# First three column tiles multiplied ahead of their norm; conv behind all gate units, A and B products behind conv

## The diff under test

Tiles 0, 1 and 2 are multiplied as x times gain only (`u_cols`, on VectorE for tiles 0 and 1, on ScalarE for tile 2). Their C times v product goes to a buffer `raw` and is multiplied by the square of the reciprocal root, `Rq`, in `cv_scale`. The normed `hT` of these tiles, which gate and B units read, is written afterwards over the unnormed one. x has four column buffers in place of three; the first weight chunk is loaded at once, in two halves. The fourth B unit moves ahead of the convolution, which comes behind all gate units; the first transpose of its input stands inside that B unit. The A chunks and then the B chunks of the attention's matrices follow the convolution, with one LayerNorm group between them; the groups 1 to 3 are transposed in steps 2, 5 and 7 of the loop, and groups 2 and 3 are normed on ScalarE. w_q gets a place of its own and is loaded once K and V are made. Loads of the FFN's weights are dealt out anew over the steps.

```diff
@@ buffers
+        Rb = [buf("Rb%d" % i, [128, QW], F32, off) for i, off in enumerate((41472, 43136, 201216))]
+        Rq = [buf("Rq%d" % i, [128, QW], F32, off) for i, off in enumerate((124416, 74752, 202880))]
-        xTs = [buf("xTs%d" % i, [128, 8, QW], F32, o) for i, o in enumerate((61440, 77824, 91136))]
+        xTs = [buf("xTs%d" % i, [128, 8, QW], F32, o) for i, o in enumerate((61440, 77824, 91136, 126976))]
-        zp = buf("zp", [128, NG, TW], BF16, 126976)
-        wo = buf("wo", [128, 8, D], BF16, 126976)
+        zp = buf("zp", [128, NG, TW], BF16, 0)
+        wqT = buf("wqT", [128, 8, D], BF16, 126976)
-        zc = buf("zc", [128, P, 512], BF16, 143616)
+        zc = buf("zc", [128, P, 512], BF16, 16640)
+        wo = buf("wo", [128, 8, D], BF16, 143616)
+        raw = buf("raw", [128, 4, QW], F32, 184864)
-        wqT = buf("wqT", [128, 8, D], BF16, 77824)
@@ orders
-        CVO = [(0, 0), (0, 1), (0, 2), (1, 0), (1, 1), (1, 2), (0, 3), (1, 3)]
+        CVO = [(0, 0), (0, 1), (1, 0), (1, 1), (0, 2), (0, 3), (1, 2), (1, 3)]
-        RAFTER = {(0, 2): 1, (0, 3): 2, (2, 1): 3, (3, 1): 4, (4, 1): 5}
+        RAFTER = {(0, 0): 0, (1, 1): 1, (2, 0): 2, (2, 1): 3, (3, 1): 4, (4, 1): 5}
+        NU = 3
+        HO = order([0, 1, 3, 2, 4, NQ])
+        def normed(t, kc):
+            return d_h, 8 * (HO[t] - 1) + kc + 1
+        NSTEP = {2: 1, 5: 2, 7: 3}
-        PO += [("conv", k) for k in range(8)] + [("b", 3, 0), ("b", 3, 1)] + [("A", dc) for dc in range(8)]
+        PO += [("conv", k) for k in range(8)] + [("A", dc) for dc in range(8)] + [("B", rc) for rc in range(8)]
@@ TensorE
+                    if t < 2:
+                        q.wait_ge(d_u, 8 * t + kc + 1)
+                    elif t < NU:
+                        q.wait_ge(a_u, kc + 1)
+                    else:
+                        q.wait_ge(*normed(t, kc))
...
-            R(0)
...
-            z_t(0)
             z_t(1)
             for k in range(8):
                 conv(k)
                 if k + 2 < 8:
                     z_t(k + 2)
-            b_unit(3)
             for dc in range(8):
-                if dc == 1:
-                    n_t(0, 0)
-                    n_t(0, 1)
                 a_mm(dc)
-            n_t(1, 0)
-            n_t(1, 1)
+            n_t(0, 0)
+            n_t(0, 1)
+            for rc in range(8):
+                b_mm(rc)
             for s in range(19):
+                if s == 2:
+                    outproj(s)
...
-                if s in (1, 2):
-                    for rc in range(4 * (s - 1), 4 * s):
-                        b_mm(rc)
@@ ScalarE
+            def u_cols(t, k):
+                k0, k1 = pieces(t)[k]
+                q.wait_ge(l_xT[t % 4][k], 16 * (t // 4 + 1))
+                q.wait_ge(l_sm, 16)
+                for kc in range(k0, k1):
+                    e.activation(out=hT[:, kc, t * QW:(t + 1) * QW], in_=xTs[t % 4][:, kc, :], func=AF.Copy,
+                                 scale=sm[:, SM_GX + kc:SM_GX + kc + 1]).then_inc(a_u, 1)
+            for dc in (0, 1, 2, 3, 4, 6, 7):
                 am(dc)
-            silu(1)
+            bm(0)
+            silu(0, (0, 1))
+            bm(2)
+            silu(0, (2, 3))
+            bm(4)
+            bm(6)
@@ VectorE
+            def u_cols(t, k):
+                k0, k1 = pieces(t)[k]
+                q.wait_ge(l_xT[t % 4][k], 16 * (t // 4 + 1))
+                q.wait_ge(l_sm, 16)
+                for kc in range(k0, k1):
+                    e.tensor_scalar(out=hT[:, kc, t * QW:(t + 1) * QW], in0=xTs[t % 4][:, kc, :],
+                                    scalar1=sm[:, SM_GX + kc:SM_GX + kc + 1], scalar2=None, op0=MUL).then_inc(d_u, 1)
             def h_cols(t, k0, k1):
...
+                if t < NU:
+                    q.wait_ge(p_cv, 2 * CI[(t, 3)])
+            def cv_scale(t, c):
+                u = CI[(t, c)]
+                o = 2 * TW + t * QW
+                q.wait_ge(d_cv, u)
+                q.wait_ge(a_q, t + 1)
+                tt(cvx[:, c, o:o + QW], raw[:, u % 4, :], Rq[t][:, :], MUL).then_inc(d_sc, 1)
             stats(0)
...
             norm(0)
-            b_mul(3, 1)
             stats(1)
+            bm(1)
+            bm(3)
             nbias(1)
             norm(1)
...
+            bm(5)
+            bm(7)
@@ loads
+            e.dma_start(out=winc[:, 0, 0:4], in_=winc_d[:, 0, 0:4]).then_inc(l_wc[0], 16)
+            e.dma_start(out=winc[:, 0, 4:8], in_=winc_d[:, 0, 4:8]).then_inc(l_wc0b, 16)
             q.wait_ge(l_xT[0][2], 16)
-            load_c(0)
             load_c(1)
+            q.wait_ge(l_xT[1][2], 16)
             load_c(2)
-            q.wait_ge(l_xT[1][2], 16)
             load_c(3)
...
-            q.wait_ge(p_conv, 3)
+            q.wait_ge(p_kv, 16)
             e.dma_start(out=wqT[:], in_=wq_d).then_inc(l_wq, 16)
...
-            q.wait_ge(l_wc[1], 16)
+            q.wait_ge(l_xT[0][3], 16)
             columns(1)
+            q.wait_ge(l_wc[2], 16)
             columns(2)
-            for t in range(3, NQ + 1):
-                q.wait_ge(d_h, 8 * (t - 2))
+            columns(3)
+            for t in range(4, NQ + 1):
+                q.wait_ge(*normed(t - 4, 7))
                 columns(t)
```

More of the change, by code:

```diff
@@ L179, in sem @@
             return stack.enter_context(nc.semaphore(name))
-        l_xT = [[sem("l_xT%d_%d" % (i, k)) for k in range(5)] for i in range(3)]
+        l_xT = [[sem("l_xT%d_%d" % (i, k)) for k in range(5)] for i in range(4)]
         l_wc = [sem("l_wc%d" % c) for c in range(4)]
+        l_wc0b = sem("l_wc0b")
         l_wg = [sem("l_wg%d" % k) for k in range(4)]
@@ L185, in build_program @@
         l_wk, l_wv, l_wq, l_wo, l_wout = sem("l_wk"), sem("l_wv"), sem("l_wq"), sem("l_wo"), sem("l_wout")
-        l_gu = [sem("l_gu%d" % j) for j in range(NJ)]
+        l_gu = [sem("l_gu%d" % j) for j in range(NJ // 2)]
         l_wd = [sem("l_wd%d" % j) for j in range(NJ // 2)]
@@ L242, in build_program @@
         OUTO, RS, TO, DXO = [], [], [("R", q) for q in range(6)], []
-        TO += [("z", k) for k in range(8)] + [("n", 0, 0), ("n", 0, 1), ("n", 1, 0), ("n", 1, 1)]
+        TO += [("z", k) for k in range(8)] + [("n", 0, 0), ("n", 0, 1)]
+        NSTEP = {2: 1, 5: 2, 7: 3}
         for s in STEPS:
@@ L431, in t8, with phases @@
                 return i
+            def phases(s0, s1):
+                for t in range((s0 * TW + HT) // QW, (s1 * TW - 1) // QW + 1):
+                    q.wait_ge(*normed(t, 7))
             def R(t):
@@ L677, in pe_program @@
                     t3(s - 5)
-                if s < NB:
+                if s < NB and s != 2:
                     outproj(s)
-                else:
+                elif s >= NB:
                     gu(0, s - NB)
[L682 to L685, removed]
-                    for rc in range(4 * (s - 1), 4 * s):
-                        b_mm(rc)
+                if s in NSTEP:
+                    n_t(NSTEP[s], 0)
+                    n_t(NSTEP[s], 1)
                 if 0 <= s - 3 < NB:
@@ L768, in tap, with norm, silu @@
                              scale=sm[:, SM_CAW + c:SM_CAW + c + 1]).then_inc(a_cat, 1)
-            def silu(n):
-                for c in range(4):
+            def norm(n):
+                q.wait_ge(d_nb, n + 1)
+                for r in range(4 * n, 4 * n + 4):
+                    e.activation(out=zc[:, r, :], in_=zc[:, r, :], func=AF.Identity, scale=lns[:, 128 + r:129 + r],
+                                 bias=lns[:, 144 + r:145 + r]).then_inc(a_ln, 1)
+            def silu(n, cs=range(4)):
+                for c in cs:
                     q.wait_ge(p_nt, 2 * n + c // 2 + 1)
@@ L840, in act_program @@
             square(0)
+            cv_ev(0, 0)
             rstd_cols(0)
-            cv_ev(0, 0)
+            square(1, (0, 1))
             cv_ev(0, 1)
-            square(1)
+            square(1, (2, 3, 4))
+            cv_ev(1, 0)
+            cv_ev(1, 1)
             rstd_cols(1)
             cv_ev(0, 2)
-            cv_ev(1, 0)
-            square(2, (0, 1))
-            cv_ev(1, 1)
+            for k in (0, 1):
+                u_cols(2, k)
+                square(2, (k,))
+            cv_ev(0, 3)
+            u_cols(2, 2)
             square(2, (2,))
             cv_ev(1, 2)
-            square(2, (3, 4))
-            cv_ev(0, 3)
-            rstd_cols(2)
+            for k in (3, 4):
+                u_cols(2, k)
+                square(2, (k,))
             cv_ev(1, 3)
             square(3)
[L857 to L866, removed]
+            cv_ev(2, 0)
+            rstd_cols(2)
+            cv_ev(2, 1)
+            rstd_cols(3)
+            cv_ev(2, 2)
+            cv_ev(2, 3)
+            cv_ev(3, 0)
+            square(4, (0, 1))
+            cv_ev(3, 1)
+            square(4, (2, 3))
+            rstd_cols(4)
+            cv_ev(3, 2)
+            square(5, (0, 1))
+            cv_ev(3, 3)
+            square(5, (2, 3))
+            cv_ev(4, 0)
+            cv_ev(4, 1)
+            rstd_cols(5)
```

(130 more changed lines are left out.)

137 lines of the change are left out of this document (74 added, 63 removed).

## The computation

```python
def parallel_conv_mixer(h, ...):             # h = rmsnorm(x, mix_pre_g)
    u = h @ w_mix_in                         # 1024 -> 2560 columns
    b_a, c_a, v_a, glu_v, glu_g = split(u)   # 512 each
    y_a = b_a * causal_dwconv(c_a * v_a, conv_a_w)         # 3 taps
    z = glu_v * sigmoid(glu_g)
    z = causal_dwconv(z, conv_b_w) + conv_b_b              # 31 taps
    y_b = silu(layernorm(z, ln_b_g, ln_b_b))
    return concatenate([y_a, y_b]) @ w_mix_out

x = x + rmsnorm(parallel_conv_mixer(...), mix_post_g)
x = x + rmsnorm(cross_attention(rmsnorm(x, xa_pre_g), mem_n), xa_post_g)  # 4 heads, 256 memory rows
x = x + rmsnorm(swiglu_ffn(rmsnorm(x, ffn_pre_g)), ffn_post_g)            # hidden 2816
```

## Baseline

| | |
|---|---|
| median time | 911.8 us |
| profiled execution, its own time | 913.33 us |
| its span on the slowest core | 911.8 us |

### Profiler output for the unedited kernel

How to read it: one execution, slowest core, us unless ns; L and a number is a source line. 1 busy time by engine, 2 the same in 40 slices (tenths; PEclk the granted TensorE clock), 3 DMA queues, 4 the chain that set the end, 5 groups by cost and what they waited for, 6 DMA issues and landing times.

```text
span 911.8 us, 12832 instructions; the slowest of 8 cores (902.4 to 911.8 us)
## 1 busy us (share of the span) xinstructions
PE 852.0 (93%) x4531; PEld 419.8 (46%) x4604; DVE 411.8 (45%) x535; ACT 297.8 (33%) x534; POOL 121.9 (13%) x236
## 2 busy tenths in 40 slices
PE   3688999998688999999999999999999999999996
PEld 1344454485334444444444444444444444444443
DVE  3567666847556787776422222233222322222122
ACT  2344312142555665555623301123011331111100
POOL 0046000001122432223110000000000000000000
PEclk9799999998989999999999999999999999999999
DMA  7939541009944445564998013010121101210011
GB/s 149 275 105 160 97 68 28 12 14 173 217 116 130 124 134 141 140 142 94 182 203 208 24 70 107 33 47 24 47 95 67 46 24 46 78 62 1 1 47 69
DMA packets 25471, 86.59 MB, mean 95 GB/s; under 512 B 4768, under 2 KB 6720, under 8 KB 24640
## 3 DMA queue, kind: packets, MB, share of 16 engines
q0 software_dynamic: 6912, 33.82, 23.2%
q1 hardware_dynamic: 18496, 51.94, 16.3%
HBM read 102.75 MB, written 16.81 MB: 131 GB/s over the span
## 4 chain that ended last, share of the span: by engine, by line
PE 80%; DMA 5%; DVE 4%; issue 4%; ACT 4%; POOL 3%; SPq 0%; ACTq 0%; DVEq 0%; POOLq 0%
PE pp L423 78%; PE pp L430 2%; DMA wqT<-w_qT 2%; DMA xTs<-xT 2%; DVE hT L936 1%; DMA winc<-w_inc 1%; POOL st L1237 1%; ACT junk L785 1%; ACT pb L828 1%; DVE mx L1201 1%; DVE tm L939 1%; POOL acc L1249 0%; ACT h2T L810 0%; DVE acc L939 0%; DVE zc L1030 0%
## 5 line engine op out<-in xcount | busy, mean ns | idle before, releaser
L423 PE MATMUL pp<-h3a,wgu 128*128 128x512 bf16 x689 | 152.8, 379 | 0.8
L423 PE MATMUL pp<-h3b,wgu 128*128 128x512 bf16 x690 | 151.9, 379 | 0.7
L423 PE MATMUL pp<-wd,actb 128*128 128x512 bf16 x688 | 151.4, 379 | 0.8
L939 DVE TENSOR_TENSOR actb<-pp,sg 128x512 bf16<-128x512 f32 x88 | 60.8, 691 | 200.2 <-PE pp L423 199.9
L939 DVE TENSOR_TENSOR tm<-pp,G 128x1024 f32<-128x1024 f32 x48 | 58.7, 1224 | 137.6 <-ACT sgb L785 122.5
L838 ACT ACTIVATE sg<-pp 128x512 f32<-128x512 f32 x88 | 52.5, 597 | 199.3 <-PE pp L423 194.9
L423 PEld LDWEIGHTS pp<-h3b,wgu 128*128 128x128 bf16 x704 | 68.8, 98 | 82.3
L423 PEld LDWEIGHTS pp<-wd,actb 128*128 128x128 bf16 x704 | 68.7, 98 | 82.4
L423 PEld LDWEIGHTS pp<-h3a,wgu 128*128 128x128 bf16 x704 | 68.5, 98 | 80.9
L1232 POOL TENSOR_SCALAR st<-st 128x1 f32<-128x1 f32 x80 | 19.2, 240 | 563.6 <-ACT sgb L785 238.5
L423 PE MATMUL pp<-hT,winc 128*128 128x416 bf16 x320 | 62.2, 353 | 9.1 <-DVE hT L936 8.8
(11 more groups left out here) (115 smaller groups left out, 841.7 us busy)
## 6 DMA issues: line engine op xcount, KB each, us to landing
xr<-x SPq DMA_DIRECT2D x36, 512.0 KB, 5.5
wgu<-w_gu POOLq DMA_DIRECT2D x22, 512.0 KB, 5.5
out<-xr SPq DMA_DIRECT2D x16, 512.0 KB, 2.6
xTs<-xT SPq DMA_DIRECT2D x17, 416.0 KB, 7.3
wd<-w_dn POOLq DMA_DIRECT2D x11, 512.0 KB, 17.2
xs<-x SPq DMA_DIRECT2D x8, 512.0 KB, 6.9
x<-xr SPq DMA_DIRECT2D x8, 512.0 KB, 2.6
x<-xs SPq DMA_DIRECT2D x8, 512.0 KB, 5.9
```

The costliest lines, as they stand in the source:

```text
L423: return e.matmul(out, lhsT=lhsT, rhs=rhs, start=k == 0, stop=k == n - 1)
L939: return e.tensor_tensor(out=out, in0=in0, in1=in1, op=op)
```

## On the chip

New time over old: 1.0224, so slower.

The changed kernel takes 933.1 us against 912.35 for the one before: the ratio is 1.0224, with a 95% interval of 1.0201 to 1.0248. It is slower by 21 us. (The ratios leave out executions disturbed on one die; where one experiment's median includes them, its time is given from its ratio.)

A forecast was written before the change was run, and what follows sets the result against it. TensorE was taken to set the end, busy 99 of every 100 us from 300 us on, so gains lay earlier: 911.8 - 11 - 1.8 - 14 = 885 us, given as 886 with a microsecond for the new order; range 877 to 899.

The forecast's parts named there:

- 11 us won in the column stage: Column stage, ending at 97.5 us: multiplying tiles 0 to 2 ahead of their norm was to win 11 us.
- two norm chains: Column stage: two of the chains from load to norm that tiles pay before their matmuls were to go.
- 12 to 16 us of added VectorE work: Column stage: 12 scalings of 0.59 us, 16 gain passes and deferred norms, on an engine busy 56 us of 97.5.
- VectorE becomes the pace: Rival: in-order VectorE takes back the column stage's gain, B evictions queue at 8 us cost; about 902 us, no separate chance.
- First product near 10 us: Start of the column stage: the first matmul was expected near 10 us.
- 14 us won behind the convolution: From convolution to full pipeline: less idle time and low clock with A and B products back to back; 14 us won.
- 18 us behind the convolution: Behind the convolution: the first output product was to start about 18 us after it.
- the pipeline was to be full: Attention loop: pipeline full some 50 us after the convolution, against 69 before without the moved unit.
- 5 us for the transposes and norms pushed into later steps: Later loop steps: a cost of 5 us for transposes and norms, already subtracted in the 14 us won.
- 1.8 us at the start of the convolution: First convolution chunk: its 1.8 us wait for a transpose eviction was to be covered.

## Afterwards

### Why the prediction was wrong

The forecast was 886 us (877 to 899); measured were 933.1, on the other side. It counted 11 us won in the column stage, 1.8 at the convolution's start and 14 behind it.

**The main cause.** The column stage, the first 97 us in which the five column tiles are normed and multiplied, ends 13.1 us later, and with this stage alone put back as it was the kernel took 919.0 us instead of 933.1. The second loss lies behind the convolution: with the LayerNorm groups moved ahead of the loop the kernel took 921.5. The column stage is late for the most part (9.1 of the 13.1 us) because work of tiles 3 and 4 was moved back in the engines' in-order queues, one or two units each, to make room for the deferred norms. The norm of tile 4 stood behind a product that TensorE had yet to make, and its squares stood behind an eviction (ScalarE's copy of a product out of PSUM) of tile 3. With nothing but VectorE's queue reordered, and every pass kept, the kernel took 924.4 us; with the load and squares of tile 4 early as well, 923.1, and the stage then ended at 100.5 us on the average of the cores instead of 109.6 (96.5 before the change). The Trainium skill, PSUM — Partial Sum Buffer, section Engine vs sequencer instructions, says that the queues of ScalarE, VectorE and GpSimdE are strict FIFO; the trace agrees: without the deferred norms VectorE was idle for 12.2 us although its operand for tile 4 was ready 4 us before it began.

**"11 us won in the column stage."** The step that failed took two norm chains off the path, set 12 to 16 us of added VectorE work against them and counted 11 us won, without terms that add up to it. The first part was right as far as it went: nine of the 20 C and v units were done at 52.6 us instead of 59.6. It missed that TensorE passes tiles 3 and 4 only at the pace of their sums. The sum of tile 3 came at 61.5 us on the average of the cores, against 62.9 before, and the next two followed after 22.7 and 19.2 us instead of 14.7 and 12.8. The lead was spent before tile 3: TensorE stood for 5.8 us ahead of the sum of tile 2, whose last adds came behind two deferred norm passes of 4.57 us in VectorE's queue. The queue positions of tiles 3 and 4 then made the loss.

**"VectorE becomes the pace."** That was named as the strongest way to the other side, at 902 us. It holds for a part only. VectorE was busy for 73.9 us of the longer stage instead of 55.8, so 18.1 more and not 12 to 16. But with all 24 deferred norm passes left out, 14 us of VectorE time at 0.59 us each, the kernel took 928.1 us, 5.5 less: the sum of tile 3 came 3.3 us earlier and the distances behind it were still 23.1 and 20.3 us. The diff showed the order of the queues plainly; the forecast counted what was added to a queue and not what stood ahead of what.

**"First product near 10 us."** It came at 11.7, and the second unit then waited until 24.6 us for its weights, which were loaded beside the next tile. No run took that wait alone away. With the first loads kept and the queues reordered the stage ended 4.0 us later than before the change, so in that kernel no more than about this is left for it; that is an estimate.

**"14 us won behind the convolution."** The size was off first, and then the sign. The first output product was to start 18 us behind the convolution; it took 21.8, for it waited 4.7 us for w_out, whose load was issued behind the last convolution chunk, as before, and took 20.8 us to land. Step 4 of the loop, from which on the pipeline was to be full, began 60.5 us behind the convolution, not 50, against 69.1 before without the moved B unit: 8.6 us won there and not 19. Then "5 us for the transposes and norms pushed into later steps" was the mis-sized term. Each of the two LayerNorm groups normed in the loop stretched its step from 11.85 to 17.6 us. The step behind the first of them took 13.8 us, that behind the second 13.5, so the two groups cost some 15 us where the forecast had 5. Norm, table load and silu put 7 us on ScalarE in such a step, which was then busy 15.4 of 17.6 us. With the groups moved ahead of the loop, into the time in which ScalarE and VectorE wait for the first output product, the kernel took 921.5 us, 12.4 us less. The forecast gave one figure for them and named no engine whose chain they would lengthen. (The Trainium skill, ScalarE: Activation LUTs, section What ACT_TABLE_LOAD costs, names 1283 ns for the load; the trace agrees with 1.28 us. The page adds about 1380 ns of drain to every switch of tables; here the trace differs, for the load began right behind the instruction ahead of it and the ACTIVATE behind it 0.02 us after its end.)

**"1.8 us at the start of the convolution."** Right: with its first transpose inside the B unit ahead of it, the convolution follows without a wait (1.81 us before), at 216.08 us behind the transposes of 215.64.

**What stays open.** The two losses were removed one at a time, never together. If they add, 14.3 and 12.4 us off 933.1 leave about 906 us, 6 below the kernel before; that is an estimate from two runs. Of the column stage's 13.1 us the two reorderings took back 9.1. How the remaining 4.0 divide between GpSimd's sum beside the norms, the 12 scalings and the new order of the loads was not isolated. Why the load of w_out takes 20.8 us, and what an earlier issue would give, was not tested.

### What to carry to other kernels

When work is deferred to let an engine start early, write down for each in-order queue what now stands ahead of the next tile's critical instructions, and keep those where they were; the deferred work goes behind them, not between. An early start is worth nothing if a later tile's chain ends when it did before. Work moved into a pipelined loop is priced by the step it lands in: its latency on the engine that carries the step's chain, table loads included, not by that engine's average load.

### What the runs showed of the hardware that was not expected

A norm pass of VectorE with two inputs in SBUF (128x416, f32 to bf16) took 0.64 us alone and up to 2.37 us while GpSimd added squares; four of them took 7.39 us beside GpSimd's sum and 2.33 without. The kernel before shows it too, where nothing had been made of it:

```profile
66.62 2.34 DVE L936 SCALAR_TENSOR_TENSOR hT<-xTs,sm,Rb 128x416 bf16<-128x416 f32 x4 [3.01 <-ACT Rb L736]
69.38 5.71 DVE L936 SCALAR_TENSOR_TENSOR hT<-xTs,sm,Rb 128x416 bf16<-128x416 f32 x4
```

So the overlap of the two engines gave back most of what an early sum of tile 4 would have gained: with its load and squares early, that sum came only 0.9 us earlier. In that run the matmuls that wait for the four passes start 2.25 us apart, and GpSimd's adds took 2.12 to 2.17 us each: about one pass came through for each add. The Trainium skill, GPSIMD Engine Reference, section Specifications, says that GpSimd shares its SBUF interfaces with VectorE and contends with instructions that have two SBUF inputs; the trace agrees, and the size of it is measured here.

A wait costs more than its length. TensorE stood for 7.35 us ahead of the sum of tile 4; the sum then took 1.73 us where the one before took 0.86, and the 34 matmuls behind it 7.46 us, where 32 take 5.79 at the full clock:

```profile
80.00:88.00 8.00, 0.89 (x2) 0.56 (x3) 8.00 (x7) 1.77 (x3) 7.57 (x6) 0.78 0.48 139
88.00:97.00 9.00, 8.60 (x38) 3.89 (x37) 4.01 (x6) 4.05 (x8) 1.38 (x3) 0.82 0.89 147
```

The granted clock of these stretches is a mix of its two levels, 1.2 and 2.4 GHz. Over the column stage the same 320 C and v matmuls were busy 69.8 us instead of 62.2. So of the 15.6 us that this core lost up to the gate units 7.6 are longer matmuls and not waits; how much of that is the clock's was not separated, for matmuls that come in twos between waits also take longer one by one at the full clock (0.51 us for two at 99.16 us, where the granted clock was 1.00). The same shows in the loop, where the step behind a stretched one ran at 0.85.
